# Output projection with early rows and column roots, ordered modulation columns, RWKV entry without mask waits, row sums of squares in front

### What does this kernel compute?

```python
mod = silu(c) @ w_ada + b_ada                       # shift, scale, gate for two sub-layers
h = rms_norm(x) * (1 + sc_m) + sh_m
proj = h @ w_in
rw_out = rwkv7_time_mix(...)                        # 6 heads of 64
sb_out = stick_breaking_attention(...)              # 6 heads of 64
pool_out = multiscale_pool(...)
x = x + gt_m * (concat(rw_out, sb_out, pool_out) @ w_out)
h = rms_norm(x) * (1 + sc_f) + sh_f
x = x + gt_f * moe_ffn(h)                           # 64 routed experts, top 6, and one shared
out = rms_norm(x) * g_final
```

### Which lines change?

The sums of squares in front come from ScalarE's accumulation along each token row, `[128, 8]` values in all. Their roots are taken there, and a matmul of the broadcast column with the identity spreads them over the partitions. The transposed x stands in `mixed` and x itself in `hT`, the scaling writes from one to the other, and the masks for attention are made by GpSimd in front.

```diff
-        xT = hT
+    xT = mixed[:, 0:DK, :]
+                a(nc.scalar.activation(sq[:], xt[i], ACT.Square, accum_out=rcol[:, i:i + 1]))
...
+            a(nc.scalar.activation(rcol[:], rcol[:], ACT.Sqrt, scale=1.0 / D, bias=eps_rms[:]), "rms")
...
+                    last = nc.tensor.matmul(bank[5 + h][:, q * P:(q + 1) * P], rcol[:, i:i + 1].to_broadcast([P, P]), ident[:],
+                                            start=True, stop=True)
...
-            nc.vector.memset(o, 0.0).then_inc(masks, 1)
-            nc.vector.memset(osq, 0.0).then_inc(masks, 1)
...
             for k in range(DK):
-                if k == 0:
-                    dve.wait_ge(xT_saved, 16)
-                nc.vector.scalar_tensor_tensor(out=hT[:, k, :], in0=hT[:, k, :], scalar=mod[:, SC_M, k:k + 1],
+                nc.vector.scalar_tensor_tensor(out=hT[:, k, :], in0=xT[:, k, :], scalar=mod[:, SC_M, k:k + 1],
                                                in1=rstd[:], op0=ALU.mult, op1=ALU.mult).then_inc(scaled, 1)
+            dve.wait_ge(xT_saved, 16)
+            dve.wait_ge(scaled, DK)
+            nc.vector.memset(o, 0.0).then_inc(zeroed, 1)
+            nc.vector.memset(osq, 0.0).then_inc(zeroed, 1)
```

```diff
-                last = nc.tensor.matmul(out_[:, g * DK + j:g * DK + j + 1], sums[:, g, j::DK], ones[:, 0:1],
+                last = nc.tensor.matmul(out_[:, g * DK + j:g * DK + j + 1], sums[:, g, j * P:(j + 1) * P], ones[:, 0:1],
                                         start=True, stop=True, skip_group_check=True)
```

```diff
-            pe.wait_ge(zeroed, ZEROED)
             for i in range(PAIRS):
...
                     project("k")
+                    if i == 0 and hf == 0:
+                        pe.wait_ge(zeroed, ZEROED)
                     pe.wait_ge(Sr.sem, before(Sr, "y{}", hf))
...
+                    if i == 0 and hf == 0:
+                        pe.wait_ge(masked, MASKED)
                     stage("At", B("a"), turn, [])
```

```diff
         def sums(pe, t, j):
-            pe.wait_ge(So.sem, So.at(f"sq{j}"))
-            for h in range(NH):
-                last = nc.tensor.matmul(bank[5 + h][:], ones[:], sq[j % 2][:, h * HALF:(h + 1) * HALF],
-                                        start=(j == 0), stop=(j == DK - 1))
+            for i in range(TT):
+                last = nc.tensor.matmul(bank[5][:, i:i + 1], squares[j][:, i * P:(i + 1) * P], ones[:, 0:1],
+                                        start=(j == 0 and i == 0), stop=(j == 1), skip_group_check=True)
             t(last, f"sum{j}")
+
+        def rows(pe, t, j):
+            pe.wait_ge(Vo.sem, Vo.at(f"x1_{2 * j + 1}"))
+            for g, b in enumerate((4, 7)):
+                if j >= 1:
+                    pe.wait_ge(So.sem, So.at(f"row{j - 1}{g}"))
+                for q in range(4):
+                    i = 4 * g + q
+                    last = nc.tensor.transpose(bank[b][:, q * P:(q + 1) * P], xT[:, j, i * P:(i + 1) * P], ident[:])
+                t(last, f"row{j}{g}")
...
+                if n == 4:
+                    rows(pe, t, 0)
+                if n % 2 and n < 2 * DK - 1:
+                    rows(pe, t, n // 2 - 1)
                 for k in KORDER:
                     last = product(n, k)
                 t(last, f"o{n}")
-                if n % 2:
-                    sums(pe, t, n // 2 - 2)
-            sums(pe, t, DK - 2)
-            sums(pe, t, DK - 1)
...
+            rows(pe, t, DK - 2)
+            pe.wait_ge(Vo.sem, Vo.at(f"add{DK - 2}"))
+            sums(pe, t, 0)
+            pe.wait_ge(So.sem, So.at(f"sq{DK - 1}"))
+            sums(pe, t, 1)
+            pe.wait_ge(Vo.sem, Vo.at("rstd"))
...
+            rows(pe, t, DK - 1)
...
-            for h in range(NH):
-                c_ = slice(h * HALF, (h + 1) * HALF)
-                dve.wait_ge(So.sem, So.at(f"rms{h}"))
-                v(nc.vector.reciprocal(rstd[:, c_], rstd[:, c_]))
+            dve.wait_ge(So.sem, So.at("rms"))
+            v(nc.vector.reciprocal(rcol[:], rcol[:]), "rstd")
```

More of the change, by code:

```diff
@@ L219, in build @@
     rstd = at_ctx(early, "rstd", [P, T])
+    negge = at_ctx(early, "sb_negle", [P, P])
+    negone = at_ctx(early, "sb_negone", [P, P])
+    cap = at_ctx(early, "sb_cap", [P, P])
+    xT = mixed[:, 0:DK, :]
     xT_saved = sem("xT_saved")
     with ExitStack() as s:
-        xT = hT
         WA = 4
@@ L226, in build @@
         cc = at_ctx(s, "cc", [P, DK])
+        sq = at_ctx(s, "fr_sq", [P, D])
+        rcol = at_ctx(s, "fr_rcol", [P, TT])
         Tn, Vn, Sn, Pn = phase("front")
@@ L230, in build @@
         c_in, b_in = sem("c_in"), sem("b_in")
-        xt = [mixT[:, i, :] for i in range(TT)]
-        sq = [mixT[:, k, :] for k in range(DK)]
+        xt = [hT[:, i, :] for i in range(TT)]
         block = s.enter_context(nc.Block())
@@ L281, in _ @@
             blocks(near_lt, lt, 16)
-            p(pl.tensor_tensor(far_lt[:], lt[:], near_lt[:], ALU.subtract), "masks")
+            p(pl.tensor_tensor(far_lt[:], lt[:], near_lt[:], ALU.subtract))
+            p(pl.tensor_tensor(negge[:], lt[:], ident[:], ALU.add))
+            p(pl.tensor_scalar(negge[:], negge[:], -1.0, None, ALU.mult))
+            p(pl.tensor_scalar(negone[:], ones[:], -1.0, None, ALU.mult))
+            p(pl.tensor_scalar(cap[:], gt[:], 3.0e38, None, ALU.mult))
+            p(pl.memset(gcols[:, 0:1], 0.0))
         @block.scalar
@@ L297, in _ @@
                                        bank[2 + i % 2][:].rearrange("p (k t) -> p k t", k=4), ACT.Copy), f"xT{i}")
+                act.wait_ge(Sn.sem, Sn.here())
+                a(nc.scalar.activation(sq[:], xt[i], ACT.Square, accum_out=rcol[:, i:i + 1]))
+            act.wait_ge(Pn.sem, Pn.at("eps"))
             act.wait_ge(Sn.sem, Sn.here())
[L299 to L302, removed]
+            a(nc.scalar.activation(rcol[:], rcol[:], ACT.Sqrt, scale=1.0 / D, bias=eps_rms[:]), "rms")
             for h in range(NH):
-                act.wait_ge(Tn.sem, Tn.at(f"sum{h}"))
-                a(nc.scalar.activation(rstd[:, h * HALF:(h + 1) * HALF], bank[5 + h][:], ACT.Sqrt,
-                                       scale=1.0 / D, bias=eps_rms[:]), f"rms{h}")
+                act.wait_ge(Tn.sem, Tn.at(f"rstd{h}"))
+                a(nc.scalar.activation(rstd[:, h * HALF:(h + 1) * HALF], bank[5 + h][:], ACT.Copy), f"rstd{h}")
         @block.tensor
@@ L324, in _ @@
                     t(last, f"x{i}{n}")
-            for k in range(DK):
-                pe.wait_ge(Sn.sem, Sn.at(f"sq{k}"))
-                for h in range(NH):
[L328 to L331, removed]
+            pe.wait_ge(Vn.sem, Vn.at("rstd"))
+            for h in range(NH):
+                for q in range(4):
+                    i = 4 * h + q
+                    last = nc.tensor.matmul(bank[5 + h][:, q * P:(q + 1) * P], rcol[:, i:i + 1].to_broadcast([P, P]), ident[:],
+                                            start=True, stop=True)
+                t(last, f"rstd{h}")
             pe.wait_ge(Vn.sem, Vn.at(f"ada{DK - 1}"))
@@ L392, in build @@
         g_in = sem("sb_g_in")
-        masks = sem("sb_masks")
-        cap = at_ctx(s, "sb_cap", [P, P])
+        zeroed = sem("sb_zeroed")
         steps = [(e, g, j) for g, j in NSTEP for e in range(2)]
@@ L453, in _ @@
             pl = nc.gpsimd
-            pool.wait_ge(masks, 7)
             pl.sem_inc(Ta.sem, Ta.total())
@@ L542, in _ @@
         def _(dve):
-            nc.vector.memset(o, 0.0).then_inc(masks, 1)
-            nc.vector.memset(osq, 0.0).then_inc(masks, 1)
[L545 to L550, removed]
             for k in range(DK):
-                if k == 0:
-                    dve.wait_ge(xT_saved, 16)
-                nc.vector.scalar_tensor_tensor(out=hT[:, k, :], in0=hT[:, k, :], scalar=mod[:, SC_M, k:k + 1],
+                nc.vector.scalar_tensor_tensor(out=hT[:, k, :], in0=xT[:, k, :], scalar=mod[:, SC_M, k:k + 1],
                                                in1=rstd[:], op0=ALU.mult, op1=ALU.mult).then_inc(scaled, 1)
+            dve.wait_ge(xT_saved, 16)
+            dve.wait_ge(scaled, DK)
+            nc.vector.memset(o, 0.0).then_inc(zeroed, 1)
+            nc.vector.memset(osq, 0.0).then_inc(zeroed, 1)
+            dve.wait_ge(zeroed, 2)
             for k in range(DK - 2):
@@ L606, in _ @@
         def _(pe):
-            pe.wait_ge(masks, 7)
             with pe.Fori(0, PAIRS) as i:
@@ L927, in _ @@
             pl = nc.gpsimd
-            for n in "rkv":
-                pl.memset(u[n][:, 0:1], 0.0).then_inc(zeroed, 1)
+            for X in (Tr, Vr, Sr, Pr):
+                pl.sem_inc(X.sem, X.total())
+            for x in (last_ln, cur, u["k"][:, 0:1], u["r"][:, 0:1], u["v"][:, 0:1], E1["y1"], E1["g1"], E1["v1"]):
+                pl.memset(x[:], 0.0).then_inc(zeroed, 1)
             pl.memset(E1["reset"][:], 1.0).then_inc(zeroed, 1)
-            for x in (E1["g1"], E1["v1"], E1["y1"], last_ln, cur):
-                pl.memset(x[:], 0.0).then_inc(zeroed, 1)
             pool.wait_ge(zeroed, 9)
```

(77 more changed lines are left out.)

32 lines of the change are left out of this document (13 added, 19 removed).

### What does the profiler show before the change?

The page is one execution under the profiler, slowest core; times in us unless marked ns, Lnnn a source line. Parts: engine busy times, 40 slices in busy tenths (PEclk is TensorE's granted clock), DMA queues, the critical chain, the costliest instruction groups (busy, mean ns, idle before and its releaser), DMA issues. The chain is left out here.

```text
span 2031.1 us, 38789 instructions
## 1 busy us (share of the span) xinstructions
PE 1860.6 (92%) x12344; PEld 924.6 (46%) x12345; DVE 795.8 (39%) x1390; ACT 849.3 (42%) x1117; POOL 374.7 (18%) x556
## 2 busy tenths in 40 slices
PE   6989898889989988989978999999999999999991
PEld 4434343356566557667633543333333333333330
DVE  6852525635446545621168512222222222222224
ACT  3352535323234333411180145555555555555553
POOL 0030302101111101110003312222222222222220
PEclk8989999979999999999989999999999999999996
DMA  9800100300010100060040378999999999999957
GB/s 383 317 25 0 31 0 0 65 0 2 3 34 3 34 2 3 2 238 7 0 179 8 135 268 288 314 336 335 340 340 338 349 361 338 340 336 329 328 155 269
DMA packets 112546, 346.96 MB, mean 171 GB/s; under 512 B 15040, under 2 KB 36928, under 8 KB 109888
## 3 DMA queue, kind: packets, MB, share of 16 engines
q1 hardware_dynamic: 91072, 282.13, 37.5%
q0 software_dynamic: 19584, 60.31, 12.5%
q10 hardware_dynamic: 1792, 3.17, 0.4%
HBM read 298.92 MB, written 57.67 MB: 176 GB/s over the span
## 5 line engine op out<-in xcount | busy, mean ns | idle before, releaser
L2091 PE MATMUL bank<-hT,ex_xT 128*64 128x512 f32 x1056 | 467.3, 595 | 1.4 <-ACT ex_xT L2148 1.4
L2093 PE MATMUL bank<-ex_wgu,ex_xT 128*64 x1056 | 467.3, 595 | 0.0
L2126 ACT ACTIVATE hT<-ex_wgu 128x2048 f32 x134 | 255.2, 1905 | 58.0 <-DVEq L2195 58.0
L2091 PEld LDWEIGHTS bank<-hT,ex_xT 128*64 128x64 f32 x1056 | 139.2, 137 | 271.5 <-issue 263.7
L2106 PE MATMUL bank<-hT,ex_hidT 128*64 128x512 f32 x536 | 244.4, 599 | 2.7 <-ACT hT L2131 2.7
L2109 PE MATMUL bank<-ex_wd,ex_hidT 128*64 x536 | 244.3, 598 | 0.0
L2208 DVE TENSOR_TENSOR ex_sig<-ex_sig,bank 128x256 f32<-128x256 f32 x66 | 27.8, 422 | 476.0 <-ACT ex_sig L2158 476.0
L2158 ACT ACTIVATE ex_sig<-bank 128x256 f32<-128x256 f32 x66 | 25.3, 383 | 309.4 <-PE bank L2093 309.4
L2093 PEld LDWEIGHTS bank<-ex_wgu,ex_xT 128*64 128x64 f32 x1056 | 139.2, 137 | 0.0
L2131 ACT ACTIVATE hT<-ex_wd 128x2048 f32 x66 | 126.0, 1909 | 0.0
L2106 PEld LDWEIGHTS bank<-hT,ex_hidT 128*64 128x64 f32 x536 | 67.9, 136 | 124.9 <-issue 117.0
(11 more groups left out here) (506 smaller groups left out, 3181.5 us busy)
## 6 DMA issues: line engine op xcount, KB each, us to landing
ex_wgu<-in_w_exp_gu SPq DMA_DIRECT2D x64, 2048.0 KB, 9.6
ex_wd<-in_w_exp_down_rows SPq DMA_DIRECT2D x64, 1024.0 KB, 10.2
ada_late<-in_w_ada SPq DMA_DIRECT2D x8, 2048.0 KB, 8.3
wada<-in_w_ada SPq DMA_DIRECT2D x8, 1024.0 KB, 10.7
ex_wgu<-ffn_rows SPq DMA_DIRECT2D x16, 512.0 KB, 9.3
h_rows<-ex_wgu SPq DMA_DIRECT2D x9, 512.0 KB, 2.9
mixed<-in_x SPq DMA_DIRECT2D x8, 512.0 KB, 7.7
x_transposed<-hT SPq DMA_DIRECT2D x1, 4096.0 KB, 17.4
```

Of the source, the lines that this page charges most:

```text
L2091: nc.tensor.matmul(bank[2 + q % 2][HB:P, :], xbT[q % 2][:, k, HB:P], b_gu[:, k * GU:(k + 1) * GU], start=(k == 0), stop=(k == DK - 1))
L2093: last = nc.tensor.matmul(bank[2 + q % 2][0:HB, :], xbT[q % 2][:, k, 0:HB], wgu[:, bass.ds(slot, 1), k, :].rearrange("p b n -> p (b n)"), ...
L2126: nc.scalar.activation(b_gu[:, h * KH * GU:(h + 1) * KH * GU], wgu[:, bass.ds(slot, 1), h * KH:(h + 1) * KH, :].rearrange("p b k n -> p (b ...
```

### What were the times without the change?

| what | us |
|---|---|
| median of three runs | 2034.82 |
| lowest and highest run | 2034.12, 2038.98 |
| the profiled execution's own time | 2032.85 |
| its span in the trace | 2031.1 |
| TensorE matmul busy in the span | 1860.6 |
| VectorE, ScalarE, GpSimd busy | 795.8, 849.3, 374.7 |
| mean granted TensorE clock | 0.961 |

### Did it help?

Change in run time: -1.5%.

The changed kernel takes 2005.26 us (median of four runs, 2003.60 to 2007.32); beside it on the same chip the kernel before took 2036.28 us. The ratio is 0.9848 with a 95% interval from 0.983 to 0.9865, so the kernel is about 1.5% faster. The profiled execution took 2005.09 us, its span is 2003.1 us against 2031.1 before: 28.0 us between the two traces. Single executions of the kernel before lay between 2030.49 and 2041.22 us, so what follows compares stages inside the two traces.

A forecast was written before the change was run, and what follows sets the result against it. The experts, about half of the time, stay as they are, so length lost by earlier stages comes off the end. Gains of 17, 5.8, 1 and 0.7 us sum to 24.5 us, giving 2010 us, range 2000 to 2017.

The forecast's parts named there:

- output projection: End of the output projection: narrow sums and early row sets make it 17 us less, the forecast's largest part.
- RWKV's entry: TensorE idles 7.04 us until GpSimd has copied the masks; about 5.8 us of it go.
- late modulation products: 15.14 us on the path before RWKV; neighbouring columns, with TensorE mostly at half clock, were given 1 us.
- The end behind the last product: Output projection's end: last square, two short sums, root, spreading, one row set and leaving the block, estimated at 8.5 us.
- the last product was to end 3.5 us earlier in the stage: Output projection: sums leave the product loop, six transpose sets enter, so the last product ends some 3.5 us earlier.
- the front's products: Modulation products in front: given nothing for neighbouring columns.
- The front: Scaling starts about 2.6 us earlier, but attention waits for VectorE's transfer-paced sums and norm: 0.7 us.
- The strongest way to the other side: Row sets stall six product groups by about 4 us each; routing waits 15 us for its row store: about 2049 us.
- the high end: Top of the forecast range, 2017 us, holding if half of the projection's gain is lost.

### Why the prediction came so near, and where its terms missed

The forecast was 2010 us and a gain of 24.5 us; the kernel took 2005.26 us, and its trace is 28.0 us shorter. The main cause is that the early stages stand one behind the other, and each lost work or waiting at its boundary: 12.7 us at the output projection, 7.2 us at RWKV's entry, 5.9 us in the late modulation products and 4.4 us in front, while 2.2 us came back behind them. The forecast named these four places, but three of its four sizes were off: 4.3 us too much in one place and 8.6 us too little in two others. That the sum came within 5 us is in part luck.

The output projection was put at 17 us and gave 12.7 us. The mechanism was right: ScalarE's 15.00 us of row copies stood behind the last product, and with all transposes into rows put back behind the root, alone, the stage took 7.05 us longer. Two sizes were wrong. The end behind the last product was estimated at 8.5 us and is 11.1 us: the two "short" sums and the spreading are 48 small matmul instructions and take 3.63 and 3.41 us, partly at a lower granted clock (mean 0.86 from 988 to 1000 us). And the last product was to end 3.5 us earlier in the stage but ended 1.4 us earlier. Here the forecast's own terms, 8.85 us of sums less six sets of transposes of about 1 us, give about 2.9 us, and from the first to the last update of x1 the loop did lose 2.6 us (93.46 to 90.86). The time up to the first update grew by 1.2 us (31.63 to 32.79), its first eight products taking 6.54 us, not 5.52. In the timeline of the kernel before, and then in that of the kernel after:

```profile
885.61 5.52 PE L1357 MATMUL bank<-mixed,ex_wgu 128*128 128x512 f32 x8 [2.56 <-DMA ex_wgu<-in_w_out]
```

```profile
869.08 6.54 PE L1365 MATMUL bank<-mixed,ex_wgu 128*128 128x512 f32 x8 [2.70 <-DMA ex_wgu<-in_w_out]
```

This does not come from the change: the granted clock was 0.50 from 868 to 874 us, and in the other six traces, of kernels that run the same steps up to there, these products took from 5.25 to 6.79 us.

The two changes of this stage do not add up. With early rows but the old sums and wide root the stage gained 1.8 us over the kernel before: the end lost 7.6 us, but the row sets between the products made the last product 5.8 us later. With the new sums but the rows at the end it gained 5.65 us: the last product came 7.7 us earlier, but the end grew by 2.0 us, as the copies began 8.8 us behind the last product and not 6.5. With both it gained 12.7 us, and the end alone lost 11.3 us. In the kernel before, the wide reciprocal (6.56 us) ran under the row copies and cost nothing. Once the copies were moved, it ended the stage.

RWKV's entry was put at 5.8 us. Putting the wait for all masks back alone returned a 7.03 us idle time on TensorE, and 5.9 us of it reached the first head mean (17.4 us against 11.5). This step was right. Between the two traces the stretch is 7.2 us shorter. The other 1.4 us are the products of k behind the entry, 9.86 us before and 8.46 us after, where the granted clock came back to full at about 460.2 and 441.3 us. That is not what the wait does: with it put back they took 8.55 us, and in five other traces without it from 8.66 to 10.01 us. The 0.8 us lost in the rest of RWKV is also within what executions differ by (417.6 to 419.4 us in the eight traces).

The late modulation products were put at 1 us and gave 5.9 us; the front's products were put at nothing and gave 0.8 us (7.77 to 6.99 us). The step that failed was to price them by the length of single weight loads: 190 ns for neighbouring columns against 312 ns for every eighth column at the full clock, 337 against 335 ns at half, with TensorE at half clock for most of the stretch. What counts is how closely the loads follow each other. With every eighth column the 64 matmuls took 15.14 us in two executions, one every 0.24 us, although the full clock lasted 2.4 us into them in one and 4.9 us in the other. With neighbouring columns they follow at about 0.11 us at the full clock (64 in 9.22 us, with 4.3 us of that at half) and at 0.22 us at half (32 in 6.99 us in front, where the granted clock was 0.50). So the forecast was nearly right at half, and the order pays at the full clock, and there by a factor of two. An estimate from these spacings: the 2.4 us at the full clock in the kernel before would hold some 22 of the matmuls and not 10, and the products would have taken about 11.6 us.

The Trainium skill, in "SBUF — State Buffer", section "Door 1: The DMA port swizzle (why `[64,N]` ≈ `[32,N]`)", says that memory is read in lines of 16 bytes and that each step to a new line pays, so that a stride beyond 4 float32 values is not free; the old order steps by 8. The trace agrees at the full clock, with 0.24 us against 0.11, while at half the stride costs little, 0.24 us against 0.22; no run here shows whether the lines are the cause.

How long the full clock lasts in these products does not hang on the order, as far as these traces show. The kernel after, and the same kernel with the columns in the old order, kept it for 4.9 us. With the ordered columns the products took 11.23 and 11.29 us in two other traces, of kernels whose code up to there is the same, where the clock fell after about 2.6 us. So some 2 us of the 5.9 can be there in one execution and not in the next.

The front was put at 0.7 us and gave 4.4 us. It was right that attention starts when VectorE has added the late weight rows, not when TensorE is ready: from the start of the last of these sums to attention's first step it is 13.7 us before and after. Two steps failed. The first is the start of that chain: the first scaling came 5.4 us earlier (44.73, not 50.16), and the forecast counted only the memsets and masks, 2.6 us. It put at nothing that the change also moves the 4 MB store of the transposed x behind attention's weight loads. In the kernel before, the loads waited behind that store (11.94 us for one issue), and the sync queue held the block. With the store put ahead of the loads again, alone, the first scaling came 2.3 us and attention's first step 2.5 us later, so more than half of the front's gain is this order. The second is that the forecast let only 0.7 us of its 2.6 through, as the sums are paced by transfers. But these transfers are issued once the first sum has freed a buffer, at 62.10 us before and 59.14 us after, so they moved along with it. With the modulation's columns in the old order, alone, attention's first step came 0.9 us later; the rest was not separated.

The strongest way to the other side, row sets that stall the products and a routing stage that waits for its later row store, did not come. A row set takes 1.04 us in the loop and the products follow at once, and from the routing's first scaling to the experts' first matmul it is 128.7 us before and 128.9 us after. The 1.4 us lost behind the projection lie mostly in the last 80 us; what causes that was not tested. (Half of the projection's 17 us lost would have made 2018.5 us, a little past the 2017 named for the high end.)

### What carries over to other kernels?

When work is taken from a stage's end, look at what ran beside it at no cost, because that ends the stage next; here two changes worth 1.8 and 5.65 us alone were worth 12.7 us together. Ask of each block which engine leaves it last, the DMA-issuing one included: a large store in front of small loads can hold the issuing queue, and with it every engine. And where matmuls have one moving column, time the spacing of weight loads at either clock, not the length of one load.

### What did the runs show of the hardware?

Weight loads of every eighth float32 column are paced alike at both clock levels, about 0.24 us for each matmul with its load (64 in 15.14 us, 32 in 7.77 us); loads of neighbouring columns are not, about 0.11 us at the full clock and 0.22 us at half (64 in 9.22 us, 32 in 6.99 us).

With the same code for them, the granted clock fell between about 2.6 and 5.5 us after the late modulation products began, and they took from 8.64 to 11.29 us in six traces with neighbouring columns.

A DMA's issue can itself take long: the same weight load was issued in 2.62 to 3.24 us in the six traces where it stood ahead of the 4 MB store, and in 11.94 and 11.21 us in the two where it stood behind it.
